# Delta stage: rows of summed decays turned from the sums by token instead of multiplied out with a triangle

## The chip, the cores and the metric

The kernel runs on one core of a Trainium2 chip. The metric is the device time of one execution in microseconds. Before the change the median of three runs is 2131.71 us (2131.68, 2131.71 and 2133.35).

## What is computed

The reference is two model blocks one behind the other, for 512 tokens of width 1024 in float32. The second block has a gated delta rule with eight heads of 128 channels. The part that matters here, cut from the reference:

```python
G = jnp.cumsum(g..., axis=-1)
tril = jnp.tril(jnp.ones((CHUNK, CHUNK), dtype=bool))
decay = jnp.exp(jnp.where(tril, G[..., :, None] - G[..., None, :], -jnp.inf))
kb = k * beta[..., None]
A = jnp.where(tril_strict, jnp.einsum('bhncd,bhnsd->bhncs', kb, k) * decay, 0.0)
...
qk = jnp.where(tril, jnp.einsum('bhncd,bhnsd->bhncs', q, k) * decay, 0.0)
q_dec = q * jnp.exp(G)[..., None]
```

`g` is the logarithm of a decay, one number for each token and head; `G` is its running sum inside a chunk. The matrix `decay` needs `G` twice: along the rows (by token) and along the columns.

## The kernel before

**The engines' programs.** Every engine has its own list of instructions, written out by hand in this order; semaphores tie them together. The eight PSUM banks are given out in rotation by a plan (`make_plan`): each job (a name and a number, such as `dc` 5) takes the next bank, and PE waits before it with `bank_free` until the job that held the bank has been put away by ACT or DVE. `put_away(name, i)` is that same count for a named job, and `finished(name, i)` counts PE's jobs in their order.

**The delta stage.** Tokens lie in four tiles of 128, and heads in two halves of four. A block `b` is one tile (`b // 2`) with one half (`b % 2`), so there are eight. The stage first projects the 24 channel tiles of q, k and v (the jobs `dc`, one for each step i, in the order of `DC_ORDER`: k, then q, then v). The first ten steps run as five pairs in a scheme with sums of halves (L715); from i = 10 on each step is a plain gemm of eight f32 products of 128x512 (`gemm`, L1870). Behind a gemm PE runs what the tables `lengths_at`, `turned_lengths_at`, `decays_at` and `queries_at` name for that step:

- `lengths` (L2035) and `turn_lengths` (L2044): sums of squares, and their transposes, four tiles at a time.
- For the two blocks of `decays_at(i)`: the group `gb`, which makes for each of four heads a 128x128 tile whose every row is `G` of the 128 tokens, and the group `kk`, k times k transposed. `decays_at` names two blocks in each of the steps 10 to 13.
- `qk` for the blocks of `queries_at(i)`.

`each` writes one group: four heads into the four quarters of one bank. Its instructions all carry L2018, the line of its helper `mm`.

The sums by token are known by then. `summed_decays` (job `G`, behind the second pair) multiplies `g` with the same triangle `tri`, and ACT puts the result away in `c.small` at `CUM_S`, token by partition, one column for each tile and head.

**The other engines in steps 10 to 13.** ACT takes each `dc` bank through the first tap of a convolution over tokens (L2365). DVE adds three taps (L2693) and thereby puts the bank away. ACT follows with silu (L2369) and a square (L2376). DVE takes the differences of `gb` and the sums by token (L2627 to L2631); ACT puts `gb` away with an exponential and takes two more of the differences (L2246, L2332, L2333); POOL masks them (L2976); DVE multiplies them into `kk` (L2639) and puts `kk` away; POOL sets the diagonal (L2968); and ACT, at the end of a step, compacts the blocks of the step before (L2341). Then comes ACT's first tap of the next step. DVE does the key products of the second block of a step ahead of the taps of the next step.

The gemm of step 14 (`dc` 6) takes the bank that step 13 (`dc` 5) held. In step 13, `kk` 7 takes the bank of `kk` 1.

Of the kernel before, what the change touches and what calls it, by code (L numbers as in the profile page):

```python
# [26 lines left out]
P = 128  # L27
# [1577 lines left out]
def lengths_at(i):  # L1605

    return {12: 2, 16: 3}.get(i)


def turned_lengths_at(i):  # L1610

    return {10: 1, 13: 2, 17: 3}.get(i)


def decays_at(i):

    return {10: (0, 2), 11: (4, 6), 12: (1, 3), 13: (5, 7)}.get(i, ())


def queries_at(i):  # L1620

    return {13: (0, 2), 14: (4, 6), 16: (1, 3), 17: (5, 7)}.get(i, ())
# [211 lines left out]
def tokens(small, at):  # L1834

    return small[:, at:at + 32].rearrange("p (t h) -> p t h", t=TT)
# [13 lines left out]
def second_pe(c, pe):  # L1850
# [9 lines left out]
    def gemm(name, i, rhs, tiles, ready=None):  # L1860

        if c.reused(name, i):
            pe.wait_ge(*c.bank_free(name, i))
        bank, at = c.bank(name, i), c.plan.first[name, i]
        for k in range(tiles):
            if k == 0 or (at + k) % CHUNK == 0:
                pe.wait_ge(*c.landed(at + k))
            if ready:
                pe.wait_ge(c.sem(ready), k + 1)
            m = pe.matmul(bank, c.weight(at + k), rhs(k), start=k == 0, stop=k == tiles - 1)  # L1870
        m.then_inc(c.sem("job_done"), 1)
# [52 lines left out]
    for i in range(3 * IH):  # L1924
        t, hd = 1 + i // IH, i % IH
# [26 lines left out]
    for i in range(n + Y2_LATE):  # L1952
        if i < n:
            t, hd = i // HA, i % HA
# [6 lines left out]
        if 0 <= i - P2_LATE < n:  # L1961
            j = i - P2_LATE
# [6 lines left out]
        if 0 <= i - O2_LATE < n:  # L1969
            j = i - O2_LATE  # L1970
            t, hd = j // HA, j % HA
# [18 lines left out]
        if turns_x(i):  # L1990
            j = i // 4
# [7 lines left out]
            m.then_inc(done, 1)  # L1999

    tri = c.view(MSK_, 9, P)[:, TRI, :]
    g = tokens(c.small, G_S)
    q, k_, v_ = c.view(Q_, DH, S), c.view(K_, DH, S), c.view(V_, DH, S)
    st = c.view(ST_, DH, P)

    def heads(b):
        return range(4 * (b % 2), 4 * (b % 2) + 4)

    def each(name, b, f):

        pe.wait_ge(*c.bank_free(name, b))
        bank = c.bank(name, b)
        for j, hd in enumerate(heads(b)):
            m = f(bank[:, j * P:(j + 1) * P], j, hd)
        m.then_inc(done, 1)

    def mm(out, lhsT, rhs, start=True, stop=True):
        return pe.matmul(out, lhsT, rhs, start=start, stop=stop)  # L2018

    def ts(b):  # L2020
        return slice(b // 2 * P, b // 2 * P + P)
# [7 lines left out]
    def lengths(u):  # L2029

        pe.wait_ge(*c.bank_free("l2", u))
        squares[0] += 4
        pe.wait_ge(c.sem("squares2"), squares[0])
        for r in range(4):
            m = pe.matmul(c.bank("l2", u)[r * BLK:(r + 1) * BLK], c.ones[:, 0:BLK], squares_view(c, 4 * u + r),  # L2035
                          start=True, stop=True)
        m.then_inc(done, 1)

    def turn_lengths(u):

        pe.wait_ge(*c.bank_free("lt", u))
        pe.wait_ge(*c.put_away("l2", u))
        for k in range(TT):
            m = pe.transpose(c.bank("lt", u)[:, k * P:(k + 1) * P], lengths_view(c, u)[:, k * P:(k + 1) * P],  # L2044
                             c.ident[:, :])
        m.then_inc(done, 1)
# [22 lines left out]
    for i, t in list(enumerate(DC_ORDER))[2 * DC_PAIRS:]:  # L2069
        gemm("dc", t, lambda k: h[:, k, :], DT)  # L2070
        if lengths_at(i) is not None:
            lengths(lengths_at(i))
        if turned_lengths_at(i) is not None:
            turn_lengths(turned_lengths_at(i))
        for b in decays_at(i):
            each("gb", b, lambda o, j, hd: mm(o, g[:, b // 2, hd:hd + 1].to_broadcast([P, P]), tri))
            pe.wait_ge(c.sem("qkv_silu"), 8)
            each("kk", b, lambda o, j, hd: mm(o, k_[:, hd, ts(b)], k_[:, hd, ts(b)]))
        for b in queries_at(i):
            pe.wait_ge(c.sem("qkv_silu"), 8 + 4 * (b % 2) + 4)  # L2080
            each("qk", b, lambda o, j, hd: mm(o, k_[:, hd, ts(b)], q[:, hd, ts(b)]))
# [1660 lines left out]
def program(nc, plan, args):  # L3742
    with ExitStack() as ctx:
# [3 lines left out]
        @block.tensor  # L3747
        def _(pe):
            first_pe(c, pe)
            second_pe(c, pe)  # L3750
            experts_pe(c, pe)
# [78 lines left out]
```

## Time and profile before

| what | us |
|---|---|
| median of three runs | 2131.71 |
| profiled execution, device time | 2132.08 |
| its span | 2130.4 |
| PE busy in the span | 2082.8 (98%) |
| DVE busy | 1101.0 (52%) |
| ACT busy | 480.0 (23%) |
| POOL busy | 141.0 (7%) |
| stretch 1109.16 to 1146.00: PE, DVE, ACT, POOL busy | 36.84, 22.93, 29.99, 10.23 of 36.84 |
| stretch 1148.00 to 1205.00: PE, DVE, ACT, POOL busy | 56.29, 45.86, 25.32, 4.23 of 57.00 |

The span is from the first instruction to the last; the device time holds 1.7 us more around it. Times in the rows below are us from the span's start. A share over the whole span says little about one stage, so the two stretches of the delta stage stand beside it: the first holds the steps with `gb` groups, the second begins where the gemm of step 14 waits. A row of a timeline merges instructions of the same line; in brackets stands the idle time of that engine just before, and what the profile takes to have ended it. Where an instruction waits for several things, the profile names the one whose last event came last.

### The profile page before, as it was taken

How to read it: one execution, taken by the hardware profiler on the slowest of the kernel's cores; microseconds unless marked ns; L12 is line 12 of the kernel's file. 1: busy time of each engine (PE TensorE's matmuls, PEld its weight loads, DVE VectorE, ACT ScalarE, POOL GpSimd, SP SyncE). 2: the span in 40 equal slices, each digit the busy share in tenths (PEclk: the TensorE clock that was granted, in tenths of full speed). 3: DMA queues.
4: the chain of work that ended last, by engine and by line, in shares of the span. 5: the costliest groups of instructions: out<-in, count | busy, mean ns of one | idle time of the engine just before them, and what ended most of it. 6: DMA issues, size and time to landing. Idle time of an engine off the chain costs nothing.

```text
span 2130.4 us, 25495 instructions
## 1 busy us (share of the span) xinstructions
PE 2082.8 (98%) x9765; PEld 1427.4 (67%) x9765; DVE 1101.0 (52%) x2017; ACT 480.0 (23%) x1020; POOL 141.0 (7%) x277
## 2 busy tenths in 40 slices
PE   9999999999999999999999999999999999999997
PEld 5745874778888887446875498888845545545452
DVE  7875776688888432396456854344455111111115
ACT  3145111122222001317448233111001000000002
POOL 0000000000000000000102130000001000000001
PEclk9999999999999999999999999999999999999999
DMA  4291222435553311221221103222344999999997
GB/s 171 99 318 67 68 90 89 178 121 186 187 185 118 99 64 70 79 80 63 77 80 60 60 21 134 81 94 83 139 197 189 407 427 428 427 421 428 427 428 295
DMA packets 46123, 385.41 MB, mean 181 GB/s; under 512 B 7145, under 2 KB 7273, under 8 KB 20777
## 3 DMA queue, kind: packets, MB, share of 16 engines
q1 hardware_dynamic: 31536, 317.39, 37.9%
q0 software_dynamic: 14176, 49.06, 6.6%
q10 hardware_dynamic: 289, 17.30, 2.3%
q8 instruction: 81, 1.33, 0.3%
q14 instruction: 41, 0.34, 0.0%
HBM read 369.54 MB, written 35.68 MB: 190 GB/s over the span
## 4 chain that ended last, share of the span: by engine, by line
PE 90%; DMA 4%; DVE 4%; DVEq 1%; issue 1%; ACT 1%; SPq 0%; ACTq 0%
PE banks L715 35%; PE banks L3290 9%; PE banks L1870 9%; PE banks L572 6%; PE banks L841 5%; PE banks L3418 5%; PE banks L3303 5%; PE banks L2018 4%; DMA arena<-in_experts 4%; PE banks L2165 3%; PE banks L1977 1%; PE banks L1959 1%; PE banks L956 1%; PE banks L932 1%; PE banks L1920 1%
## 5 line engine op out<-in xcount | busy, mean ns | idle before, releaser
L715 PE MATMUL banks<-ring 128*128 128x256 f32 x1888 | 438.3, 380 | 5.3 <-ACT ring L804 4.6
L715 PEld LDWEIGHTS banks<-ring 128*128 128x128 f32 x1888 | 357.7, 190 | 59.2 <-ACT ring L804 7.2
L715 PE MATMUL banks<-arena,ring 128*128 128x256 f32 x1640 | 383.3, 379 | 0.4 <-DVE banks L810 0.4
L715 PEld LDWEIGHTS banks<-arena,ring 128*128 128x128 f32 x1640 | 311.0, 190 | 45.5 <-issue 2.0
L1870 PE MATMUL banks<-arena,ring 128*128 128x512 f32 x432 | 187.8, 593 | 0.7 <-DVE arena L2693 0.7
L1870 PEld LDWEIGHTS banks<-arena,ring 128*128 128x128 f32 x432 | 81.4, 190 | 100.3 <-issue 98.7
L3418 PEld LDWEIGHTS banks<-arena 128*128 128x128 f32 x1024 | 118.3, 194 | 30.2 <-issue 29.0
L2246 ACT ACTIVATE arena<-banks 128x512 f32<-128x512 f32 (+3 forms) x156 | 81.3, 536 | 235.0 <-PE banks L715 85.9
L841 PE MATMUL banks<-arena,ring 128*128 128x512 f32 x304 | 133.5, 594 | 0.0
L3418 PE MATMUL banks<-arena 128*128 128x128 f32 x1024 | 124.2, 280 | 5.7 <-issue 4.6
L3562 DVE TENSOR_TENSOR arena<-arena,banks 128x256 f32<-128x256 f32 x32 | 13.5, 420 | 216.4 <-ACT arena L3525 216.4
L3290 PE MATMUL banks<-ring,arena 128*64 128x512 f32 x528 | 118.6, 597 | 3.8 <-DMA ring<-in_experts 3.8
L3290 PE MATMUL banks<-arena 128*64 128x512 f32 x496 | 110.8, 595 | 3.0 <-DMA arena<-in_experts 3.0
L841 PEld LDWEIGHTS banks<-arena,ring 128*128 128x128 f32 x304 | 57.5, 190 | 72.1 <-issue 70.8
L816 DVE COPY banks<-banks 128x256 f32<-128x256 f32 x63 | 27.2, 432 | 141.4 <-PE banks L715 139.3
L1301 DVE SCALAR_TENSOR_TENSOR arena<-arena,vecs 128x512 f32<-128x512 f32 x120 | 85.4, 747 | 3.3
L2018 PE MATMUL banks<-arena 128*128 128x128 f32 x720 | 85.1, 276 | 1.2 <-issue 0.7
L2018 PEld LDWEIGHTS banks<-arena 128*128 128x128 f32 x720 | 82.6, 192 | 3.9 <-issue 2.7
L572 PE MATMUL banks<-arena,ring 128*128 128x256 f32 x352 | 79.9, 388 | 3.9 <-DVE arena L1475 3.9
L3290 PEld LDWEIGHTS banks<-ring,arena 128*64 128x64 f32 x528 | 36.4, 137 | 70.3 <-issue 70.2
L803 ACT ACTIVATE banks<-banks 128x256 f32<-128x256 f32 x63 | 23.2, 368 | 265.4 <-PE banks L715 265.4
L3290 PEld LDWEIGHTS banks<-arena 128*64 128x64 f32 x496 | 35.1, 137 | 70.1 <-issue 70.1
(420 smaller groups left out, 2486.9 us busy)
## 6 DMA issues: line engine op xcount, KB each, us to landing
arena<-in_experts SPq DMA_DIRECT2D x52, 2048.0 KB, 23.5
ring<-in_stream SPq DMA_DIRECT2D x94, 1024.0 KB, 4.9
ring<-in_experts SPq DMA_DIRECT2D x44, 2048.0 KB, 21.8
arena<-in_w_adaT POOLq DMA_DIRECT2D x48, 512.0 KB, 4.6
ring<-in_down SPq DMA_DIRECT2D x16, 704.0 KB, 5.5
expert_results<-arena POOLq DMA_DIRECT2D x60, 128.0 KB, 7.3
arena<-modulation_rows POOLq DMA_DIRECT2D x5, 512.0 KB, 7.0
arena<-in_xT SPq DMA_DIRECT2D x2, 1024.0 KB, 7.0
```

The lines of the kernel that those rows point to most:

```text
L572: m = pe.matmul(out, weights[:, k * P:(k + 1) * P], moving[:, k, :], start=first and k == 0, stop=k == DOWN_K - 1, skip_group_check=True)
L715: m = pe.matmul(out, weights[:, k * P:(k + 1) * P], moving[:, k, :], start=first and k == 0, stop=k == 3, skip_group_check=True)
L816: v.tensor_copy(h.c21, h.c22)
L841: m = pe.matmul(bank, c.weight(at + k), rhs(k), start=k == 0, stop=k == tiles - 1)
L1301: m = v.scalar_tensor_tensor(cv[:, t, :], u[:, t, j:j + S], w, cv[:, t, :], ALU.mult, ALU.add)
L1870: m = pe.matmul(bank, c.weight(at + k), rhs(k), start=k == 0, stop=k == tiles - 1)
L2018: return pe.matmul(out, lhsT, rhs, start=start, stop=stop)
L2165: m = pe.matmul(bank, mg[:, k, t * P:(t + 1) * P], c.weight(at + DT * k + 4 * f, 4), start=k == 0, stop=k == DT - 1)
L2246: a.activation(out, bank[:, 0:cols], func, **kw).then_inc(c.emptied("act", name, i), 1)
L3290: m = pe.matmul(out[side * SLOTS:(side + 1) * SLOTS], row, w[:, k, side, :], start=d == 0, stop=d == DT - 1)
L3303: m = pe.matmul(out[side * SLOTS:(side + 1) * SLOTS], row, w[:, f, side, :], start=f == 0, stop=f == 3)
L3418: m = pe.matmul(c.ps[:, T_BANK + side, k * P:(k + 1) * P], htok[:, t, d * P:(d + 1) * P], slots[:, t, :], start=t == 0, stop=t == TT - 1)
```

## The change

In the loop over `decays_at(i)`, the group `gb` no longer multiplies `g`, broadcast over 128 columns, with the triangle `tri`. It transposes the column of sums `cum` (from `CUM_S`), broadcast over 128 columns, with the identity. Ahead of each such group PE waits until job `G` has been put away, since the sums are read from `c.small`. `g` is still used by `summed_decays`.

```diff
-    g = tokens(c.small, G_S)
+    g, cum = tokens(c.small, G_S), tokens(c.small, CUM_S)
...
         for b in decays_at(i):
-            each("gb", b, lambda o, j, hd: mm(o, g[:, b // 2, hd:hd + 1].to_broadcast([P, P]), tri))
+            pe.wait_ge(*c.put_away("G", 0))
+            each("gb", b, lambda o, j, hd: pe.transpose(o, cum[:, b // 2, hd:hd + 1].to_broadcast([P, P]), c.ident[:, :]))
             pe.wait_ge(c.sem("qkv_silu"), 8)
             each("kk", b, lambda o, j, hd: mm(o, k_[:, hd, ts(b)], k_[:, hd, ts(b)]))
```

No instruction moves: the new ones stand where the old ones stood. PE's list at step 10, with the semaphores that each row waits for (`banks` is PSUM, `small` holds the columns by token, `ident` the identity; L2077 is `gb` after the change, and the rows with `arena` alone are `kk`):

```order
 L2044 MATMUL banks<-ident,arena 128x128 [waits emptied_act,emptied_dve]
 L2044 MATMUL banks<-ident,arena 128x128 x3
-L2018 MATMUL banks<-arena,small 128x128 [waits emptied_dve]
-L2018 MATMUL banks<-arena,small 128x128 x3
+L2077 MATMUL banks<-ident,small 128x128 [waits emptied_dve,emptied_act]
+L2077 MATMUL banks<-ident,small 128x128 x3
 L2018 MATMUL banks<-arena 128x128 [waits emptied_dve,qkv_silu]
 L2018 MATMUL banks<-arena 128x128 x3
```

Each `gb` group has four instructions before and after; the wait for ACT's count comes on top.

## Rows read from the trace of the kernel before

**Rows 1.** The page: busy us (share) and instructions; the chain that ended last.

```profile
PE 2082.8 (98%) x9765; PEld 1427.4 (67%) x9765; DVE 1101.0 (52%) x2017; ACT 480.0 (23%) x1020; POOL 141.0 (7%) x277
PE 90%; DMA 4%; DVE 4%; DVEq 1%; issue 1%; ACT 1%; SPq 0%; ACTq 0%
```

**Rows 2.** Lines L2018, L2044: records, ns min/median/max, first and last start.

```profile
L2018 PE MATMUL banks<-arena,small x64: 273/275/376, 1109.6 to 1145.1; 128*128 128x128 f32 x64
...
L2044 PE MATMUL banks<-ident,arena x16: 272/272/273, 1094.6 to 1181.4; 128*128 128x128 f32 x16
L2044 PEld LDWEIGHTS banks<-ident,arena x16: 139/141/142, 1094.4 to 1181.3; 128*128 128x128 f32 x16
```

**Rows 3.** Timeline of PE, delta stage: start, length, what, idle before.

```profile
1109.16 0.60 PE L2044 MATMUL banks<-ident,arena 128*128 128x128 f32 x4
1109.60 1.06 PE L2018 MATMUL banks<-arena,small 128*128 128x128 f32 x8
1110.49 1.06 PE L2018 MATMUL banks<-arena 128*128 128x128 f32 x8
...
1145.23 2.84 PE L2018 MATMUL banks<-arena 128*128 128x128 f32 x24
1148.78 1.55 PE L1870 MATMUL banks<-arena,ring 128*128 128x512 f32 x3 [0.71 <-DVE arena L2693]
...
1183.34 41.37 PE L1870 MATMUL banks<-arena,ring 128*128 128x512 f32 x96
...
1228.64 0.66 PE L2091 MATMUL banks<-ident,arena 128*128 128x128 f32 x4 [1.72 <-ACT arena L2369]
```

**Rows 4.** Timeline of ACT, steps 11 to 13.

```profile
1120.24 0.69 ACT L2365 ACTIVATE arena<-banks,vecs 128x512 f32<-128x512 f32 x1 [1.22 <-PE banks L1870]
...
1132.65 0.69 ACT L2365 ACTIVATE arena<-banks,vecs 128x512 f32<-128x512 f32 x1
...
1142.05 3.47 ACT L2341 ACTIVATE arena<-arena 32x128 f32<-32x128 f32 x8
1145.55 0.69 ACT L2365 ACTIVATE arena<-banks,vecs 128x512 f32<-128x512 f32 x1
```

**Rows 5.** Timeline of DVE, steps 10 to 13.

```profile
1119.76 1.12 DVE L2639 SCALAR_TENSOR_TENSOR arena<-banks,small,arena 128x128 f32<-128x128 f32 x4 [0.40 <-POOL arena L2976]
1121.03 2.40 DVE L2693 SCALAR_TENSOR_TENSOR arena<-banks,vecs,arena 128x511 f32<-128x511 f32 x3 [0.15 <-ACT arena L2365]
...
1133.44 2.40 DVE L2693 SCALAR_TENSOR_TENSOR arena<-banks,vecs,arena 128x511 f32<-128x511 f32 x3 [2.06 <-ACT arena L2365]
...
1141.37 1.13 DVE L2639 SCALAR_TENSOR_TENSOR arena<-banks,small,arena 128x128 f32<-128x128 f32 x4 [2.33 <-POOL arena L2976]
...
1146.34 2.39 DVE L2693 SCALAR_TENSOR_TENSOR arena<-banks,vecs,arena 128x511 f32<-128x511 f32 x3 [2.06 <-PE banks L2018]
```

**Rows 6.** Stretches: length, busy of PE, PEld, DVE, ACT, POOL; clock, DMA.

```profile
691.90:698.60 6.70, 4.88 (x12) 3.93 (x13) 6.44 (x6) 0.00 (x0) 0.00 (x0) 0.50 0.93 381
...
1879.70:1883.00 3.30, 3.30 (x17) 3.30 (x17) 0.00 (x0) 0.00 (x0) 0.00 (x0) 0.50 0.97 355
...
2080.00:2095.00 15.00, 10.96 (x52) 4.12 (x50) 4.48 (x11) 0.38 (x1) 1.04 (x2) 1.00 1.00 427
988.80:992.20 3.40, 3.40 (x29) 3.20 (x28) 2.38 (x12) 3.34 (x13) 0.00 (x0) 1.00 0.39 157
```

**Rows 7.** Timeline of PE where it idles longest.

```profile
693.72 6.57 PE L572 MATMUL banks<-arena,ring 128*128 128x256 f32 x18 [3.92 <-DVE arena L1475]
...
1879.23 5.44 PE L3418 MATMUL banks<-arena 128*128 128x128 f32 x32 [4.60 <-issue]
...
2089.37 3.65 PE L3290 MATMUL banks<-ring,arena 128*64 128x512 f32 x16 [2.30 <-DMA ring<-in_experts]
2094.77 1.51 PE L3290 MATMUL banks<-arena 128*64 128x512 f32 x6 [1.74 <-DMA arena<-in_experts]
```

**Rows 8.** Groups of PE by line in 988.8 to 992.2: busy, mean ns.

```profile
L1987 PE MATMUL banks<-ident,arena 128*128 128x128 f32 x8 | 1.0, 272 | 0.0
L1967 PE MATMUL banks<-ident,arena 128*128 128x128 f32 x4 | 0.8, 273 | 0.0
```

## The prediction

> **What bounds the kernel now.** I read the busy shares and the chain of waits first, then the timeline of the stage that the change is in. TensorE (PE) is busy for 2082.8 of 2130.4 us, and 90% of the chain that ended last is PE [rows 1]. A reader would conclude that every microsecond taken from PE shortens the kernel. That holds only where PE itself is what ends last, so the stage must be read by itself. In it, steps i = 10 to 13 each run one gemm of `dc` and then two groups `gb` and two groups `kk`; these are the eight `gb` groups that the change touches, and all lie between 1109.60 and about 1145.2 us.
>
> In these 36 us PE never idles, but right behind them the `dc` gemm of step 14 waits 0.71 us, until 1148.78, for VectorE (DVE) at L2693 [rows 3]. By the plan that gemm takes the bank that held `dc` of step 13, so it waits for the last of DVE's three taps of step 13: they begin at 1146.34 and take 2.39 us [rows 5]. So there is a gate at about 1148.7, behind all eight groups. Whether the change gains anything depends on what sets that gate.
>
> The row of DVE at 1146.34 names PE (L2018) as what ended its idle time [rows 5]. I do not believe it. The code waits there for two things: the job of that `dc` gemm, which was over by about 1142.3, when PE went on, and ScalarE's (ACT's) first tap, L2365. ACT's tap ran from 1145.55 for 0.69 us, to 1146.24, and DVE began 0.10 later; in step 12 ACT's tap ended at 1133.34 and DVE began at 1133.44, again 0.10 later, and there the row names ACT [rows 4, 5]. So ACT is the releaser. ACT's tap of step 13 in turn follows its compaction L2341, which runs from 1142.05 for 3.47 us and ends at 1145.52, with no idle time between [rows 4]. ACT works through a loop with DVE and POOL: tap, DVE's taps, silu, exponentials, POOL's masks, DVE's key products, compaction. Its taps of steps 11, 12 and 13 begin at 1120.24, 1132.65 and 1145.55, a period of 12.4 and 12.9 us. In step 11 ACT still idled 1.22 us for PE; in steps 12 and 13 it did not [rows 4]. The loop is thus the slower partner from step 11 on, and PE only still looks busy because it started ahead of the loop.
>
> **The groups themselves.** Before, one group `gb` of four heads is eight records in the trace (two for each f32 product) and advances PE by 1110.49 - 1109.60 = 0.89 us. Turning four 128x128 tiles, as the group L2044 does just before, is four records and advances PE by 1109.60 - 1109.16 = 0.44 us [rows 2, 3]. The single durations, 272 and 275 ns, hardly differ; it is the count that halves. Eight groups save 8 x (0.89 - 0.44) = **3.6 us of PE time**. The unknown is that no row turns a column that is broadcast. Its bounds are no saving at all (0.89 as now) and the 0.44 of dense tiles; I take 0.44. Below it nothing points, above it the fourth rival prices it.
>
> **The added wait.** It waits for ACT to have put the sums `G` away, which happens long before 1109: the lengths that PE turns at 1109.16 were put away by ACT behind them. The group `kk` also opens with two waits (the order's rows above show them) and takes the same time as `gb`, which opens with one (both 1.06 us in their rows) [rows 3]. I cost it at nothing; if it showed, it would be inside the idle time that comes next. The queues of ACT, DVE, POOL and SP keep their instructions in their order.
>
> **Where the 3.6 us go.** PE reaches the gate 3.6 us earlier less one wait on the way: the second `kk` group of step 13 takes the bank of a `kk` group that DVE empties at 1141.37 + 1.13 = 1142.50 [rows 5]. PE began that group at 1145.23 [rows 3] and would now arrive at 1141.63, so it stands about 0.7 us. What is left before the gate takes 2.84 us as now [rows 3] and ends at about 1145.2.
>
> The gate itself moves only as far as the loop does. The one place where the loop still waited for PE is ACT's tap of step 11. Two groups lie ahead of it, so it begins 0.9 us earlier. But DVE's taps of step 11 then begin behind its key products of step 10, which end at 1119.76 + 1.12 = 1120.88 and hang on POOL and ACT, not on PE; the taps begin at 1121.03 now [rows 5]. So the loop gains between 0.15 and, since DVE's next instruction can start a little before the end of the one ahead, 0.25 us. I take **0.2 us**; everything behind it, the gate too, comes 0.2 earlier (1148.55). From there PE runs on without a wait, the last 96 gemm records in one piece, and its next wait, 1.72 us until 1228.64, is for ACT's work on PE's own last gemm [rows 3]; a shift at the gate reaches the end whole, in either direction.
>
> So of 3.6 us, 0.2 are kept and the rest becomes idle time: 0.7 before the `kk` group and 1148.55 - 1145.2, **3.4 us in one piece**, in front of step 14.
>
> **What the idle time costs.** Here the change adds something that is not in its diff. In this trace PE idles longer than 2.4 us inside the work twice: 3.92 us until 693.72 and 4.60 us until 1879.23 [rows 7]. Around both the granted clock falls to 0.50 (1.2 instead of 2.4 GHz): in 691.9 to 698.6 and in 1879.7 to 1883.0 [rows 6]. Idle pieces of 2.30 and 1.74 us near 2090 leave it at 1.00 [rows 6, 7]. A piece of 3.4 us lies between, 0.5 from the one that fell and 1.1 from the one that did not, so I take a fall as likely. Its price by the rows: 3.3 us at half speed, all of it busy, lose 1.65; 6.7 us with PE busy for 4.88 lose 2.4 [rows 6]. In the second case 1.8 us of the slow stretch lay in idle time, and cost nothing; a short slow stretch with as much in idle time loses (3.3 - 1.8) / 2 = 0.75. Bounds: nothing and 2.4; I take **1.5 us**. The gemm of step 14 stands there, so PE works through the whole of it.
>
> **Sum.** -0.2 + 1.5 = +1.3 us. The profiled execution took 2132.08 us (span 2130.4), so it would take 2133.4. The median of the three runs is 2131.71, 0.4 below the profiled one; I state the forecast against the median: **2133.0 us**, +0.06%. A difference of 0.2% (4.3 us) is about the least that a measurement of this kernel can tell from no change, so the forecast is "no measurable change".
>
> **Rivals.**
> 1. Idle time without a fall of the clock. The 2.30 us row speaks for it, the 3.92 us row against. Then -0.2: **2131.5**.
> 2. The gain is kept. If the row at 1146.34 is right that DVE waited for PE, the gate moves with PE: 2131.71 - 3.6 = **2128.1**, faster by 0.17%. For it speaks that row and the chain's 90%; against it the constant 0.10 us behind ACT's tap and the loop's period.
> 3. The clock falls sooner, because turns do not hold it up. A stretch of 3.4 us from 988.8 with twelve turns of L1987 and L1967 in it ran at 1.00 [rows 6, 8], which speaks against it. If it fell in step 13, where twelve turns (lengths, two `gb`) stand close together, the last 2.84 us before the gate would take 5.7 and end at about 1148.1, still ahead of 1148.55, and leave no long idle piece: -0.2, **2131.5**. The Trainium skill says so ("TensorE: Matmul & The Clock Gate", Part 4: PE-mode transpose): the full clock does not engage for its transpose mode. By that page the time would be the 2131.5 just given; the row at 988.8 does not bear it out.
> 4. Slower by more than 0.2%: the turn of a broadcast column does not overlap with its neighbours. Place: the eight `gb` groups; price: a load of 141 and a pass of 272 ns one behind the other [rows 2], 4 x 0.41 = 1.65 us a group, 0.76 more than now. Eight make 6.1; 0.7 are swallowed at the gate: +5.4, **2137.1**. It decides from (4.3 + 0.7) / 8 = 0.63 us more a group, 0.38 us a turn instead of 0.11. Nothing shows it: the same broadcast column, loaded for a plain product, holds up nothing now (`gb` takes the 1.06 us of `kk` [rows 3]).
>
> **How the numbers follow.** Forecast 0.63; rival 1 0.24; rival 2 0.05; rival 3 0.04; rival 4 0.04. The range reaches from rival 1 with half a microsecond for the spread of the runs (2131.0) to a fall of the price 2.4 (2131.71 - 0.2 + 2.4 = 2133.9, with 0.3 for the spread 2134.2); it leaves out rivals 2 and 4 and the tails of the rest, about 0.15. Faster by over 0.2% needs more than all of the saving: 0.02. Slower by over 0.2% is rival 4 and little else: 0.04. Within: 0.94.
>
> **What would show it.** Right: `gb` groups of four records that advance PE by 0.44 us; PE idle about 3.4 us in front of the `dc` gemm of step 14, ended by DVE L2693 at about 1148.5; ACT's taps still 12.4 and 12.9 us apart; the granted clock 0.50 for a few us around or behind that idle piece, and about the old distance from there to the end plus the loss. Wrong: the gate 3 us earlier (rival 2), the idle piece with the clock at 1.00 (rival 1), `gb` groups of 1.5 us (rival 4), or a chain that no longer passes through L2365 and L2341 of ACT there.

## The result and the profile after

Twenty executions of the changed kernel have a median of 2135.74 us (2134.46 to 2136.23); twenty of the kernel before, run beside them, 2132.62 (2131.31 to 2133.67). The ratio is 1.0014 with a 95% interval of 1.0008 to 1.0021, so the change costs about 3.1 us. That is less than 0.2%, but it lies clear of zero, and it lies outside the forecast range: +1.3 us and at most 2134.2 were forecast. Executions of one kernel scatter over 1.8 and 2.4 us here, and over 1.2 to 4.1 in the experiments, which every comparison below has to live with. The profiled execution after took 2135.42 us with a span of 2133.7; the profiled one of before had 2132.08 and 2130.4.

First the groups themselves, in the records of L2077 (min/median/max ns, first and last start), which answer to [rows 2]:

```profile
L2077 PE MATMUL banks<-ident,small x32: 272/273/323, 1109.8 to 1141.6; 128*128 128x128 f32 x32
```

There are 32 records where there were 64. The timeline of PE in the stage (start, length, what, idle time before), which answers to [rows 3]:

```profile
1109.39 0.60 PE L2044 MATMUL banks<-ident,arena 128*128 128x128 f32 x4
1109.83 0.60 PE L2077 MATMUL banks<-ident,small 128*128 128x128 f32 x4
1110.26 1.06 PE L2018 MATMUL banks<-arena 128*128 128x128 f32 x8
...
1142.67 2.92 PE L2018 MATMUL banks<-arena 128*128 128x128 f32 x24 [0.74 <-DVE arena L2640]
1148.82 8.83 PE L1870 MATMUL banks<-arena,ring 128*128 128x512 f32 x16 [3.24 <-DVE arena L2694]
...
1159.27 13.90 PE L1870 MATMUL banks<-arena,ring 128*128 128x512 f32 x32
```

The same gemm of step 14, and the one behind it, in the kernel before:

```profile
1148.78 7.13 PE L1870 MATMUL banks<-arena,ring 128*128 128x512 f32 x16 [0.71 <-DVE arena L2693]
...
1157.54 13.90 PE L1870 MATMUL banks<-arena,ring 128*128 128x512 f32 x32
```

A `gb` group advances PE by 1110.26 - 1109.83 = 0.43 us, so PE does get its 3.6 us back, and then it stands: 0.74 us in front of the second `kk` group of step 13 and 3.24 us in front of the gemm of step 14. The gemm itself, 16 records that took 7.13 us in the kernel before, now takes 8.83. The gate is where it was: 1148.82 against 1148.78 [rows 3]. The work ahead of the change already runs 0.23 us later in this execution (L2044 at 1109.39 and 1109.16), so the gate came 0.19 us earlier.

What sets the gate, in the chain of waits after (start, length, what):

```profile
1142.67 2.93 PE banks L2018 x24
1145.60 0.68 ACT arena L2366
1146.33 0.04 issue
1146.37 0.75 DVE arena L2694
```

And the timelines of ACT and DVE, which answer to [rows 4, 5]; all lines behind the edit have moved by one, so L2366 is ACT's tap, L2342 its compaction, and L2694 are DVE's taps:

```profile
1119.56 0.69 ACT L2366 ACTIVATE arena<-banks,vecs 128x512 f32<-128x512 f32 x1 [0.29 <-PE banks L1870]
...
1132.67 0.69 ACT L2366 ACTIVATE arena<-banks,vecs 128x512 f32<-128x512 f32 x1
...
1142.07 3.48 ACT L2342 ACTIVATE arena<-arena 32x128 f32<-32x128 f32 x8
1145.58 0.69 ACT L2366 ACTIVATE arena<-banks,vecs 128x512 f32<-128x512 f32 x1
```

```profile
1146.37 2.39 DVE L2694 SCALAR_TENSOR_TENSOR arena<-banks,vecs,arena 128x511 f32<-128x511 f32 x3 [2.08 <-ACT arena L2366]
```

ACT's taps of steps 12 and 13 stand where they stood, and the row that named PE at 1146.34 in the kernel before now names ACT at 1146.37. The chain above still puts PE's products (L2018), which end at 1145.60, in front of ACT's tap. By the code that tap waits only for PE's `dc` gemm of its own step, which was over by about 1139.7, and ACT itself was busy with the compaction until 1142.07 + 3.48 = 1145.55. So the chain's link from PE to ACT is one of timing; that the compaction holds the gate is tested below.

Last the clock, in stretches (length, busy time of PE, PEld, DVE, ACT, POOL with their instructions, granted clock, DMA share and GB/s), which answer to [rows 6]:

```profile
1142.00:1148.80 6.80, 2.92 (x24) 2.76 (x24) 3.92 (x11) 5.43 (x11) 2.32 (x4) 1.00 0.27 114
1149.70:1153.00 3.30, 3.30 (x5) 1.35 (x4) 2.05 (x5) 3.27 (x6) 0.00 (x0) 0.50 0.00 0
...
1631.00:1634.20 3.20, 3.20 (x15) 3.20 (x16) 2.51 (x10) 0.00 (x0) 0.00 (x0) 0.50 0.00 0
```

Behind the idle piece the clock is granted at 0.50 (1.2 GHz), for a stretch of more than 3.3 us. And there is a second such stretch that the trace of before does not have, from 1631, in the routing of the experts. In front of it PE idled twice (timeline of PE after):

```profile
1628.50 0.54 PE L2222 MATMUL banks<-arena 128*128 128x160 f32 x2 [1.37 <-DVE arena L3140]
1628.87 0.97 PE L2224 MATMUL banks<-arena,ones 128*128 128x128 f32 x8
1630.99 8.99 PE L3419 MATMUL banks<-arena 128*128 128x128 f32 x64 [1.15 <-DVE arena L3215]
```

The kernel before has the same two pieces at the same distance, and there the clock stayed up (timeline, and the stretch around it):

```profile
1626.71 0.54 PE L2221 MATMUL banks<-arena 128*128 128x160 f32 x2 [1.36 <-DVE arena L3139]
...
1629.20 7.41 PE L3418 MATMUL banks<-arena 128*128 128x128 f32 x64 [1.14 <-DVE arena L3214]
```

```profile
1625.00:1640.00 15.00, 12.49 (x92) 9.66 (x92) 11.14 (x40) 2.63 (x6) 4.07 (x4) 1.00 0.19 77
```

The 3.3 us between the two profiled executions can now be followed by when the same work starts: +0.23 ahead of the change, +0.04 at the gate, +1.73 at the gemm behind step 14's (1159.27 against 1157.54), +1.79 at the routing (1628.50 against 1626.71), +3.37 at the first wide products of the experts (1639.92 against 1636.55), +3.27 at 2092.64 (2089.37 before). So the stage costs -0.19 + 1.69 = +1.5 us, and the second slow stretch 3.37 - 1.79 = +1.6.

### The profile page after: what moved, and what is told of

The parts are those of the page before. It is cut to its first block, busy times and chain, and to the rows that moved or that the text cites. A ratio compares the mean times of both kernels' runs of the same rounds, so it can differ in the third digit from the quotient of the medians.

```text
span 2133.7 us, 25439 instructions
## 1 busy us (share of the span) xinstructions
PE 2083.0 (98%) x9733; PEld 1426.2 (67%) x9733; DVE 1101.3 (52%) x2017; ACT 480.3 (23%) x1020; POOL 141.4 (7%) x277
## 4 chain that ended last, share of the span: by engine, by line
PE 88%; DVE 4%; DMA 3%; issue 2%; ACT 1%; DVEq 1%; POOL 0%; SPq 0%; POOLq 0%; ACTq 0%
PE banks L715 35%; PE banks L3291 9%; PE banks L1870 8%; PE banks L572 6%; PE banks L841 5%; PE banks L3419 5%; PE banks L3304 5%; DMA arena<-in_experts 3%; PE banks L2018 3%; PE banks L2166 3%; PE banks L1977 1%; PE banks L1959 1%; PE banks L956 1%; PE banks L932 1%; PE banks L1920 1%
## 5 line engine op out<-in xcount | busy, mean ns | idle before, releaser
L2018 PE MATMUL banks<-arena 128*128 128x128 f32 x720 | 85.1, 276 | 2.0 <-DVE arena L2640 0.7
L2018 PEld LDWEIGHTS banks<-arena 128*128 128x128 f32 x720 | 82.6, 192 | 4.9 <-issue 3.7
```

## The experiments

The theory after this reading: the loop of ACT, DVE and POOL sets the gate; PE's freed time becomes one idle piece, behind which the clock falls (1.7 us); and the program, now 1.5 us later, meets the routing so that two idle pieces which were harmless let the clock fall there as well (1.6 us). Its rivals: turning costs by itself; the second fall is chance; the gate hangs on something else.

**Turn twice.** The turns stay, but PE gets no time back.

```diff
-            each("gb", b, lambda o, j, hd: pe.transpose(o, cum[:, b // 2, hd:hd + 1].to_broadcast([P, P]), c.ident[:, :]))
+            each("gb", b, lambda o, j, hd: [pe.transpose(o, cum[:, b // 2, hd:hd + 1].to_broadcast([P, P]), c.ident[:, :]) for _ in range(2)][-1])
```

> The changed kernel, but every turn of a gb group is done twice into the same tile, so that a group takes PE 0.87 us again (8 records) and PE gets none of its time back. Theory (PE's freed time becomes one idle piece of 3.2 us in front of step 14, and the clock falls behind it): the idle piece shrinks to about 0.5 us, no fall near 1150 us, time of the kernel before less 0.2 us, ratio 0.9999. Rival (the turning itself, or its added wait, costs the 3 us): the time stays 3 us above before or rises, ratio 1.0014 or more.

Measured: 2132.02 us (2131.63 to 2132.95) against 2132.59, ratio 0.9998 (0.9989 to 1.0007). Timeline of PE and three stretches:

```profile
1141.53 1.04 PE L2077 MATMUL banks<-ident,small 128*128 128x128 f32 x8
...
1147.89 2.41 PE L1870 MATMUL banks<-arena,ring 128*128 128x512 f32 x5 [0.88 <-DVE arena L2694]
```

```profile
1149.20:1153.00 3.80, 3.80 (x10) 1.71 (x9) 1.73 (x5) 3.77 (x8) 0.71 (x2) 1.00 0.02 4
1141.00:1144.20 3.20, 3.20 (x30) 3.11 (x29) 1.73 (x7) 3.11 (x8) 2.40 (x5) 1.00 0.54 172
1629.00:1632.20 3.20, 3.20 (x17) 3.20 (x16) 2.44 (x11) 0.00 (x0) 0.00 (x0) 0.50 0.00 0
```

With 64 turns instead of 32 the loss is gone: turning and its wait cost nothing measurable by themselves, the freed time does. The idle piece is 0.88 us and the clock stays at 1.00 behind it. One thing was not expected: this execution, at 2132.95 the longest of its eleven, shows the fall in the routing although the program was not delayed (its first piece there ends at 1625.84, against 1626.71 before). So that fall can happen without the change too, in single executions.

**Fill the idle piece.** The turns stay as in the change; PE writes one `qk` group of step 13 four times instead of once.

```diff
-            each("qk", b, lambda o, j, hd: mm(o, k_[:, hd, ts(b)], q[:, hd, ts(b)]))
+            each("qk", b, lambda o, j, hd: [mm(o, k_[:, hd, ts(b)], q[:, hd, ts(b)]) for _ in range(4 if b == 2 else 1)][-1])
```

> The changed kernel, with the last qk group of step 13 written four times instead of once (the same products into the same bank), 2.7 us of PE work that fill the idle piece in front of step 14. Turns as in the change. Theory: idle about 0.6 us, granted clock 1.00 from 1140 to 1160 us and also later at 1631, ratio 0.9999 (0.2 us under before). Rival (turning costs by itself): 1.0014. Rival (the clock falls for turns, not for idle time): the clock still falls near 1150.

Measured: 2131.45 us (2131.03 to 2132.86) against 2132.59, ratio 0.9995 (0.9986 to 1.0004). Timeline of PE and stretches:

```profile
1141.62 5.60 PE L2018 MATMUL banks<-arena 128*128 128x128 f32 x48 [0.75 <-DVE arena L2640]
1147.77 2.41 PE L1870 MATMUL banks<-arena,ring 128*128 128x512 f32 x5 [0.56 <-DVE arena L2694]
```

```profile
1140.00:1149.00 9.00, 7.69 (x59) 6.74 (x59) 5.62 (x14) 7.55 (x15) 3.27 (x6) 1.00 0.27 106
1149.20:1153.00 3.80, 3.80 (x10) 1.68 (x9) 1.74 (x5) 3.79 (x6) 0.82 (x2) 1.00 0.00 0
...
1625.00:1640.00 15.00, 13.11 (x96) 10.03 (x98) 11.36 (x37) 2.77 (x6) 4.72 (x5) 1.00 0.12 45
```

Useless work of 2.7 us takes 4.3 us off the changed kernel's median (2135.74 to 2131.45; they stem from different comparisons, and against the runs of before beside each it is +3.1 and -1.1). Both slow stretches are gone from the trace. Against before the interval includes no change; the changed kernel's shortest execution (2134.46) is longer than the longest here. This is the loss shown from its other side, and it also answers the third rival: the same turns, with PE kept busy, leave the clock at 1.00. It also leaves open what brings the second fall on: the first of the two pieces in the routing ends at 1625.74 here, 0.1 us from where it ended in the experiment above, and here the clock stays up.

**More idle matmuls in the routing.** The idle piece of step 14 stays; the one at 1627 is filled by a loop that is already there.

```diff
-    spin("rank", 0, 24)
+    spin("rank", 0, 30)
```

> The changed kernel, with 30 instead of 24 idle matmuls in front of the ranks (about 1.3 us more), where PE idles 1.37 us at 1627 us; the idle piece in front of step 14 stays. Theory (the fall of the clock at 1631 is a second loss of about 1.6 us, because the idle pieces at 1627 and 1630 now weigh on the clock together): the clock stays at 1.00 there and the time is 1.6 us under the changed kernel, about +1.4 us on before, ratio 1.0007. Rival (that fall is chance of single executions and not in most of them): as the changed kernel, 1.0014.

Measured: 2134.24 us (2132.67 to 2134.76) against 2132.59, ratio 1.0007 (0.9998 to 1.0016). Two stretches and the timeline of PE:

```profile
1149.10:1152.30 3.20, 3.20 (x5) 1.23 (x4) 1.76 (x4) 3.17 (x7) 0.04 (x1) 0.50 0.00 0
1626.00:1640.00 14.00, 12.78 (x94) 9.86 (x93) 10.27 (x38) 1.78 (x6) 3.34 (x3) 1.00 0.19 76
```

```profile
1620.82 6.64 PE L2200 MATMUL banks<-ones 128*128 128x512 bf16 x30
1627.54 0.54 PE L2222 MATMUL banks<-arena 128*128 128x160 f32 x2
...
1630.03 2.16 PE L3419 MATMUL banks<-arena 128*128 128x128 f32 x17 [1.15 <-DVE arena L3215]
```

The first slow stretch is there, the second is not, and the time lies about half way: 1.65 us above before and 1.5 under the changed kernel's +3.1. The interval against before includes no change, but eight of the eleven executions are shorter than the changed kernel's shortest. The two losses are of about the same size, and here the first stands without the second.

**Shift the kernel before.** No turns and no new idle time: two `qk` groups of step 16, behind the gate, are written twice.

```diff
-            each("qk", b, lambda o, j, hd: mm(o, k_[:, hd, ts(b)], q[:, hd, ts(b)]))
+            each("qk", b, lambda o, j, hd: [mm(o, k_[:, hd, ts(b)], q[:, hd, ts(b)]) for _ in range(2 if b in (1, 3) else 1)][-1])
```

> The kernel before, with the two qk groups of step 16 written twice, which adds 8 x 0.223 = 1.8 us of PE work behind the gate and no idle time. Theory (a shift of the program by about 1.7 us is enough to let the clock fall at 1631): 1.8 + 1.6 = +3.4 us, ratio 1.0016, and a fall near 1631 in the trace. Rival (the shift does nothing more than its own length): +1.8 us, ratio 1.0008, no fall there.

Measured: 2136.10 us (2132.82 to 2136.84) against 2132.59, ratio 1.0014 (1.0005 to 1.0023). Timeline of PE and two stretches:

```profile
1172.75 3.84 PE L2018 MATMUL banks<-arena 128*128 128x128 f32 x32
...
1631.41 2.93 PE L3418 MATMUL banks<-arena 128*128 128x128 f32 x12 [1.15 <-DVE arena L3214]
```

```profile
1148.00:1155.00 7.00, 6.25 (x18) 2.95 (x18) 4.70 (x11) 5.74 (x11) 1.43 (x3) 1.00 0.00 0
1631.30:1634.40 3.10, 2.99 (x14) 2.99 (x15) 2.49 (x10) 0.00 (x0) 0.00 (x0) 0.50 0.00 0
```

1.8 us of added work cost 3.5 by the medians, and the fall near 1631 is in the trace of a kernel that does not have the first loss. The interval, 1.1 to 4.9 us, does not by itself exclude the rival's 1.8; but seven of the eleven executions, at 2135.99 and above, are longer than the longest of the 33 of before (2134.18) with 1.8 added. Nine lie at 2134.7 or above, two at 2132.8 and 2133.2. So a shift alone is followed by an added loss, in most executions by the times; that it is the fall in the routing each time is seen in the profiled one only. By the first experiment a shift is not the only way to that fall, so it is a matter of how often, not of whether.

**Take the compaction out of the loop**, in the changed kernel and, as a control, in the kernel before. ACT's compaction of a step's blocks stands behind the first tap of the step after next instead of in front of the next step's tap. The same edit in both:

```diff
         a.activation(qkv[:, t, :], bank, ACT.Copy, scale=c.vecs[:, w + 3:w + 4]).then_inc(sem("last_tap"), 1)
+        for b in decays_at(i - 2):
+            compact(b)
...
         for b in decays_at(i):
             decay_exps(b)
-        for b in decays_at(i - 1):
-            compact(b)
```

> The changed kernel, with ACT's compaction of a step's blocks moved behind the first tap of the step after next, so that it no longer stands between the exponentials and the next tap. Theory (the loop of ACT, DVE and POOL sets the gate of step 14, through the compaction's 3.5 us a step): ACT's taps come about 11 instead of 12.5 us apart, the gate moves from 1148.8 to about 1145, PE waits less than 1 us there, the clock stays at 1.00 near 1150, and the saving of the turns is kept: 3.5 us under before, ratio 0.9984. Rival (something else holds the gate): gate and time as in the changed kernel.

Measured: 2128.05 us (2127.74 to 2128.98) against 2132.84, ratio 0.9980 (0.9971 to 0.9989). Timelines of ACT and PE, and a stretch:

```profile
1128.14 0.68 ACT L2366 ACTIVATE arena<-banks,vecs 128x512 f32<-128x512 f32 x1
1128.70 3.49 ACT L2342 ACTIVATE arena<-arena 32x128 f32<-32x128 f32 x8
...
1139.70 0.68 ACT L2366 ACTIVATE arena<-banks,vecs 128x512 f32<-128x512 f32 x1
```

```profile
1144.28 6.28 PE L1870 MATMUL banks<-arena,ring 128*128 128x512 f32 x14 [0.70 <-DVE arena L2694]
```

```profile
1146.20:1152.00 5.80, 5.80 (x20) 2.93 (x19) 2.26 (x8) 5.28 (x10) 2.50 (x5) 1.00 0.00 0
```

ACT's taps of steps 12 and 13 come 11.6 us apart instead of 12.9, and the tap of step 13 now at 1139.70. The gate comes at 1144.28 instead of 1148.82; 1.0 us of that is this execution's earlier start (L2044 at 1108.37, 1109.39 after the change), so the gate itself moved by 3.5 us. PE waits 0.70 us there, and the clock stays up.

> The kernel before with the same move of the compaction, without turns. Theory (before, PE and the loop are nearly level at the gate, PE only 0.7 us ahead): the wait of 0.7 us goes and no more, ratio 0.9997. Rival (the gain of e5 comes from the compaction and not from the turns): as much as e5, 0.9984.

Measured: 2131.98 us (2130.62 to 2134.67) against 2132.84, ratio 0.9998 (0.9989 to 1.0007). Timeline of PE, and a stretch in the routing:

```profile
1147.33 3.17 PE L1870 MATMUL banks<-arena,ring 128*128 128x512 f32 x7
```

```profile
1627.30:1630.40 3.10, 2.68 (x12) 2.68 (x13) 2.54 (x9) 0.00 (x0) 0.00 (x0) 0.50 0.00 0
```

The gate is open when PE comes, so the 0.7 us wait is gone and nothing more; the shortest executions, 2130.62 to 2130.91, lie about that much under the shortest of before. The profiled execution has the fall in the routing, although it comes there 1.5 us earlier than in the kernel before, whose trace has none (1625.23 against 1626.71). Neither edit gains a measurable amount alone: the turns cost 3.1 us, and the compaction's move gains 0.9 by the medians, with none inside its interval. Together they gain 4.8 us against the same runs of before (0.9971 to 0.9989). In the traces, counted from L2044 of step 10 to the gate, both edits gain 3.71 us (35.91 against 39.62), the compaction's move 0.87 of them (38.75) and the turns the other 2.84. The loop, and in it the compaction, is what held the gate.

**Two controls on the routing.** The combined kernel, and the kernel before, each with 30 idle matmuls (the edit of the third experiment).

> e5 with 30 instead of 24 idle matmuls in front of the ranks. Theory (a shift of some us decides whether the clock falls near 1630): no fall there in any execution; 3.5 us under before, ratio 0.9984 or less, and less spread than e5. Rival (no fall near 1630 in e5 at all): as e5.

> The kernel before with 30 instead of 24 idle matmuls in front of the ranks and nothing else. Theory (in the kernel before the clock falls near 1630 only in some executions): no change in those without, 1.5 us less in those with, so the median lies 0 to 0.7 us under before, ratio 0.9997 to 1.0. Rival (the additional idle matmuls gain by themselves what e3 gained on the changed kernel): 1.5 us, 0.9993.

Measured: 2128.26 us (2127.69 to 2129.62), ratio 0.9981 (0.9972 to 0.9990), for the combined kernel; 2132.36 us (2131.29 to 2133.60), ratio 0.9999 (0.9990 to 1.0008), for the kernel before. The granted clock is 1.00 in the routing in both traces, and in that of the combined kernel without the added matmuls. The combined kernel neither gained nor scattered less, so nothing shows that the fall happens there in it; here the theory expected too much. The kernel before keeps its scatter of 2.3 us with the routing filled, so that scatter is not, or not mainly, the fall in the routing.

The traces show one other part of it, much further ahead. PE's idle piece of 3.92 us near 693 [rows 7] is the same in all ten, but the clock behind it is not. In four (before, after, shifted, and before with 30 idle matmuls) it is at 0.50 for 6.7 us or a little more [rows 6]; in the other six for about 3.3 us only, as here in turned twice, where it is back at 1.00 from 697.20 on:

```profile
693.70:697.00 3.30, 3.29 (x8) 2.64 (x9) 3.21 (x2) 0.00 (x0) 0.00 (x0) 0.50 1.01 403
```

In the four, L2044 of step 10 starts at 1109.16 to 1109.51, in the six at 1108.30 to 1108.58: about 1 us of scatter that the change has no part in. The profiled executions of before and after are both of the longer kind, so the account of their 3.3 us above does not suffer from it. What decides between the two lengths is not settled by these runs.

## Why the prediction was wrong

**What held.** The reading of the stage was right, point by point. A group takes 0.43 us (0.44 forecast). The added wait shows nowhere. The gate belongs to ACT's loop and moved by 0.19 us (0.2 forecast); the row that named PE was misleading, as argued from the constant 0.10 us behind ACT's tap and as the compaction's move shows. PE stands 0.74 us in front of the `kk` group (0.7) and 3.24 in front of step 14 (3.4). The clock falls behind that piece, and its price is 1.69 us (1.5 taken, 0 to 2.4 as bounds). The stage's own sum is +1.5, against +1.3.

**What failed** is one step: "a shift at the gate reaches the end whole, in either direction." It does not. In the profiled executions +1.73 us behind the gate became +3.37 behind the routing, where 64 records take 8.99 us instead of 7.41 with the clock at 0.50. The later part of the program has idle pieces of its own, and they do not cost the same in every execution. I had looked only for the longest pieces, 1.74 us and more [rows 7], and took those under them as harmless because the clock had stayed at 1.00 beside them in one trace. One trace was not enough for that: near 2090, where it had stayed up, three of the ten traces have it at 0.50, turned twice among them:

```profile
2090.15 5.11 PE L3291 MATMUL banks<-ring,arena 128*64 128x512 f32 x16 [2.46 <-DMA ring<-in_experts]
```

```profile
2089.80:2093.00 3.20, 2.85 (x8) 1.12 (x10) 1.78 (x5) 0.00 (x0) 0.00 (x0) 0.50 0.96 406
```

There it cost nothing, because PE's next gemm waits for a transfer (from the start of this gemm to the end of the span it is 41.0 to 41.1 us in all ten traces). At the routing it does cost. Two pieces of 1.36 and 1.14 us stand there with 1.35 us of work between them; each is short, together they are 2.5 us, more than the longest piece that I had counted as harmless. In the four traces with the fall it takes 1.3 to 1.6 us more from the first of these pieces to the first wide products of the experts. By the medians, a shift of 1.5 to 1.8 us makes this loss the usual one: filling a piece takes 1.5 us off the changed kernel (third experiment) and nothing measurable off the kernel before (the last control), and the shift without any turn costs about as much over its own length (the fourth). Why it does so stays open. The place in time alone does not decide it: of the traces that were not shifted later, those at 1625.84 and 1625.23 have the fall, and those at 1625.74 and 1626.71 do not.

So the missing term is +1.6 us, and it needed its own line in the sum: the risk, at every place behind the gate where short idle pieces of PE stand close together, that the clock falls there too. The range should have gone up by that term as well, to about 2136.

A smaller part is the yardstick. The three runs of before that were shown had a median of 2131.71; twenty have 2132.62. Against these the forecast of +1.3 would have read 2133.9, inside the range; the measured 2135.74 still would not. The prediction also took 0.2% as about the least difference that can be told from none; with twenty executions on each side 0.14% could be.

**The rivals.** The fall is in the trace, which ends the first. The second (the gain is kept) was wrong for this kernel and becomes true for the most part when the loop is made faster: with the compaction moved, the turns gain 2.84 us at the gate, where 3.6 had been worked out for a gate that moves with PE; PE still waits 0.70 us of the difference. The medians give 2131.98 - 2128.05 = 3.9 us, but that is near 3.6 by chance: the trace of the compaction alone has the fall in the routing, 1.3 us, and that of both edits has not. The third is answered by the trace after, where the clock is at 1.00 in step 13 (1142.00 to 1148.80), and by the first and second experiments, where the turns run with PE kept busy and it stays there. What the Trainium skill says there ("TensorE: Matmul & The Clock Gate", Part 4: PE-mode transpose), that the full clock does not engage for transposes, is not what the first experiment shows: 1141.00 to 1144.20, 20 of its 30 records turns, ran at 1.00. No run here has a long stretch of turns alone. The fourth is out by the 0.43 us.

## What to carry to other kernels

A busy engine in front of a gate may only be working off its lead: find what the gate waits for, by the constant distance between a releaser and what it releases over several steps, before time taken from the busy engine is counted as gain. On an engine whose clock depends on its being busy, time saved that cannot be used is not free: name the idle piece that it leaves, price the clock behind it, and then look along the rest of the program for short idle pieces beside which the clock may fall after a shift, in more than one trace. The repair is to shorten what really sets the gate: both edits together gave 4.8 us by the medians, where either one gave nothing measurable or a loss.

## What the runs showed of the hardware that had not been expected

- Two idle pieces of PE of about 1.37 and 1.15 us with 1.35 us of work between them were followed by a granted clock of 0.50 in the traces of four kernels (after, turned twice, shifted, and before with the later compaction), and not in three others that have the same two pieces (before, filled, and the combined kernel). Where one of the two was filled there was no fall in any of three traces. Two of the seven have the pieces within 0.1 us of the same time from the start of the span, one with the fall and one without.
- A single idle piece of 3.2 us (3.24 and 3.21 in two kernels) was followed by a fall of over 3.2 us, at 1.69 us of lost time for a gemm of 7.13.
- Behind the same idle piece of 3.92 us the clock was at 0.50 for 6.7 us in four traces and for about 3.3 us in six, which moves the whole program behind it by about 1 us. Beside a piece of 2.15 to 2.46 us near 2090 it fell in three of ten traces.
- The transpose of four f32 tiles advances PE by 0.43 us against 0.89 for four f32 products of the same shape, also where what is transposed is one column broadcast over 128.
